# Block transposes on the vector engine in place of tensor-engine transposes for experts 1 to 14

### Which function is being tuned?

```python
def modulate(x, g, shift, scale):
    return rmsnorm(x, g) * (1.0 + scale) + shift

def ec_moe(h, router_w, w1, w3, w2):
    B, T, D = h.shape                         # D = 1024
    xt = h.reshape(B * T, D)
    cap = EC_FACTOR * (B * T) // N_EXPERTS    # T = 1024: 128 rows each; T = 128: 16 rows each
    aff = jax.nn.softmax((xt @ router_w).astype(jnp.float32), axis=-1)
    gate_vals, idx = lax.top_k(aff.T, cap)
    xe = xt[idx]
    hid = jax.nn.silu(jnp.einsum('ecd,edf->ecf', xe, w1)) * jnp.einsum('ecd,edf->ecf', xe, w3)
    ye = jnp.einsum('ecf,efd->ecd', hid, w2) * gate_vals[..., None]
    y = jnp.zeros_like(xt).at[idx.reshape(-1)].add(ye.reshape(-1, D).astype(xt.dtype))
    return y.reshape(B, T, D)

xp = xp + g2 * ec_moe(modulate(xp, norm2_g[l], sh2, sc2), router_w[l], exp_w1[l], exp_w3[l], exp_w2[l])
...
xs = xs + g2 * ec_moe(modulate(xs, norm2_g[l], sh2, sc2), router_w[l], exp_w1[l], exp_w3[l], exp_w2[l])
```

### What does the change do?

For experts 1 to 14 both groups of tensor-engine transposes are left out. Column p*8+k of a row now belongs to partition p of block k (weights, modulation and final gain are ordered to match). Each row is moved as four quarters of 256 values: partition 32c+i of quarter tile a holds quarter c of row 32a+i. The vector engine turns each quarter tile in 32x32 blocks, four operations for the rows (between hidden blocks 6 and 7) and four for the outputs, which are then scaled in place. GpSimd computes four columns of quarter indices with two operations and issues four loads and four additions in place of one and one; the list is loaded in four pieces. Expert 0's rows and outputs and expert 15's rows keep the old way.

```diff
+            def quarter_ids(dst, e, done):
+                pool.tensor_copy(ids, lists[:, bass.ds(e * 8, 8)].rearrange("p (a w) -> p a w", w=2)[:, :, 0]).then_inc(idx_set, 1)
+                pool.wait_ge(idx_set, done - 2)
+                pool.sem_inc(idx_set, 1)
+                pool.tensor_scalar(dst, ids, 4.0, quarter, ALU.mult, ALU.add).then_inc(idx_set, 1)
+            def expert_rows(e, x_rows=False, y_rows=False):
+                pool.wait_ge(list_in, listed(e + 1))
                 pool.wait_ge(ex_full, e + 1)
+                pool.wait_ge(xgl_in, fetched(e))
...
+                    quarter_ids(icur[:, 0:4], e + 1, e * 10 + 5)
...
-                pool.indirect_dma_start(out=xg, out_offset=None, in_=h2l_d, in_offset=bass.IndirectOffsetOnAxis(
-                    ap=icur[:, 0:1].bitcast(U32), axis=0)).then_inc(xgl_in, 16)
+                    for a in range(4):
+                        pool.indirect_dma_start(out=xq[:, a, :], out_offset=None, in_=h2q_d, in_offset=bass.IndirectOffsetOnAxis(
+                            ap=icur[:, a:a + 1].bitcast(U32), axis=0)).then_inc(xgl_in, 16)
                 scatter_list(e + 2)
...
+                    quarter_ids(icur[:, 4:8], e, e * 10 + 11)
...
-                pool.indirect_dma_start(out=accl_d, out_offset=bass.IndirectOffsetOnAxis(
-                    ap=icur[:, 1:2].bitcast(U32), axis=0), in_=ye, in_offset=None, compute_op=ALU.add).then_inc(sc_l, 16)
-                pool.wait_ge(sc_l, (e + 1) * 16)
+                    for a in range(4):
+                        pool.indirect_dma_start(out=accq_d, out_offset=bass.IndirectOffsetOnAxis(
+                            ap=icur[:, 4 + a:5 + a].bitcast(U32), axis=0), in_=yq[:, a, :], in_offset=None,
+                            compute_op=ALU.add).then_inc(sc_l, 16)
+                pool.wait_ge(sc_l, added(e))
                 pool.sem_inc(e_free, 1)
...
 # vector engine
+            def x_turned(e):
+                dve.wait_ge(xgl_in, fetched(e))
+                dve.wait_ge(ex_act, e)
+                for a in range(4):
+                    ins = v.transpose(xturn[:, :, 32 * a:32 * a + 32], xq[:, a, :].rearrange("p (j k) -> p k j", k=KD))
+                ins.then_inc(ex_full, 1)
...
                     v.tensor_tensor(hid[:, fb, :], sil[:, fb % 2, :], bk[2 + fb % 2][:, 0:SLOTS], ALU.mult)\
                         .then_inc(e_hid, 1)
+                    if fb == KD - 2 and not (is_first or is_last or x_rows):
+                        x_turned(e + 1)
...
+                dve.wait_ge(e_yA, e * 4 + 5)
+                dve.wait_ge(e_yD, e * 4 + 5)
+                for a in range(4):
+                    ins = v.transpose(yq[:, a, :].rearrange("p (j k) -> p k j", k=KD), yT[:, :, 32 * a:32 * a + 32])
+                ins.then_inc(e_ty, 1)
+                dve.wait_ge(e_ty, e + 1)
+                for a in range(2, 4):
+                    ins = v.tensor_scalar(yq[:, a, :], yq[:, a, :], gcur[:, a:a + 1], None, ALU.mult)
+                ins.then_inc(e_yeD, 1)
...
 # tensor engine
             for e in range(NE - 1):
                 hidden(e)
-                pe.wait_ge(xgl_in, (e + 2) * 16)
-                pe.wait_ge(e_yeA, e + 1)
-                pe.wait_ge(e_yeD, e + 1)
-                x_turn_latent(0, KD - 1)
-                pe.wait_ge(e_hid, e * KD + (KD + 2))
-                x_turn_latent(KD - 1, KD)
+                if e == NE - 2:
+                    pe.wait_ge(xgl_in, fetched(NE - 1))
+                    pe.wait_ge(e_yeA, e + 1)
+                    pe.wait_ge(e_yeD, e + 1)
+                    x_turn_latent(0, KD)
+                pe.wait_ge(e_hid, e * KD + (KD + 1))
                 second(e)
-                pe.wait_ge(ex_act, e + 2)
-                pe.wait_ge(ex_dve, e + 2)
-                pe.wait_ge(e_yA, e * 4 + 4)
-                pe.wait_ge(e_yD, e * 4 + 4)
-                y_turned(e)
+                if e == 0:
+                    pe.wait_ge(e_yA, e * 4 + 4)
+                    pe.wait_ge(e_yD, e * 4 + 4)
+                    y_turned(e)
```

More of the change, by code:

```diff
@@ L305, in hybrid_layer, with by_block, block_rows @@
         yT = view(R_E + 4352, KD, P)
+        xturn = view(R_E + 5376, KD, P)
+        xq, yq = view(R_E + 1024, 4, 256), view(R_E, 4, 256)
+        def by_block(ap):
+            return ap.rearrange("p (q k) -> p k q", k=KD)
+        def block_rows(ap):
+            return ap.rearrange("p (k q) -> p k q", q=P)
         gflat = gt[:, :, :].rearrange("p a b -> p (a b)")
@@ L325, in hybrid_layer @@
         pair, rank_i, acur = scrap(NL, 2), scrap(NL).bitcast(I32), scrap(NL)
[L326 to L329, removed]
+        gcur, quarter, ids = scrap(4), scrap(1), scrap(4)
+        lists = scrap(8 * NE)
+        icur = scrap(8).bitcast(I32)
         head_junk = view(R_S, 2, D)
@@ L465, in hybrid_layer, with listed, fetched, added @@
         block = ctx.enter_context(nc.Block())
+        def listed(e):
+            return 64 * e + 1 if not isinstance(e, int) or e < NE - 1 else 64 * (NE - 2) + 17
+        def fetched(e):
+            return 64 * e + 16 if not isinstance(e, int) or e < NE - 1 else 64 * (NE - 2) + 32
+        def added(e):
+            return 64 * e + 16
         UNITS = []
@@ L606, in _ @@
                     start_accumulator(i - 2)
-            w13 = [w.rearrange("e (k p) f -> e p k f", p=P) for w in (exp_w1, exp_w3)]
+            w13 = [w.rearrange("e (p k) f -> e p k f", p=P) for w in (exp_w1, exp_w3)]
             w2v = exp_w2.rearrange("e (k p) d -> e p k d", p=P)
@@ L637, in load_list @@
                 sp.wait_ge(list_sc, 16 * NL * e)
-                sp.dma_start(lists[:, 2 * e:2 * e + 2], list_d[0:P, :]).then_inc(list_in, 16)
+                if e == NE - 1:
+                    sp.dma_start(lists[:, 8 * e:8 * e + 2], list_d[0:P, :]).then_inc(list_in, 16)
+                    return
+                for c in range(4):
+                    sp.dma_start(lists[32 * c:32 * c + 32, 8 * e:8 * e + 8].rearrange("p (a w) -> p a w", w=2),
+                                 list_d[0:P, :].rearrange("(a i) w -> i a w", i=32)).then_inc(list_in, 16)
             sp.wait_ge(r_act, 5)
@@ L659, in _ @@
                     load_row(e + 2)
-            sp.wait_ge(sc_l, 16 * (NE - 1))
+            sp.wait_ge(sc_l, added(NE - 2))
             for i in range(1, NT):
@@ L676, in _ @@
             sp.wait_ge(acc_init, 16 * 2 * NL)
-            sp.wait_ge(sc_l, 16 * NE)
+            sp.wait_ge(sc_l, added(NE - 2) + 16)
             sp.wait_ge(out_done, 16 * (24 + 1))
@@ L863, in scatter_list @@
                         ap=rank_i[:, c:c + 1].bitcast(U32), axis=0), in_=pair[:, c, :], in_offset=None).then_inc(list_sc, 16)
+            for c in range(4):
+                link(pool.memset(quarter[32 * c:32 * c + 32, :], float(c)))
             pool.sem_inc(e_free, 1)
@@ L867, in _ @@
             scatter_list(1)
-            with pool.Fori(0, NE - 1) as e:
-                pool.wait_ge(list_in, e * 16 + 17)
-                pool.wait_ge(ex_full, e + 1)
-                pool.wait_ge(xgl_in, (e + 1) * 16)
-                pool.tensor_copy(icur[:, 0:1], list_ids[:, bass.ds(e * 2 + 2, 1)]).then_inc(idx_set, 1)
-                pool.wait_ge(idx_set, e * 6 + 3)
-                pool.sem_inc(idx_set, 1)
-                pool.indirect_dma_start(out=xg, out_offset=None, in_=h2l_d, in_offset=bass.IndirectOffsetOnAxis(
-                    ap=icur[:, 0:1].bitcast(U32), axis=0)).then_inc(xgl_in, 16)
-                scatter_list(e + 2)
-                pool.tensor_copy(icur[:, 1:2], list_ids[:, bass.ds(e * 2, 1)]).then_inc(idx_set, 1)
-                pool.wait_ge(idx_set, e * 6 + 7)
+            h2q_d, accq_d = (d.rearrange("t (c n) -> (t c) n", c=4) for d in (h2l_d, accl_d))
@@ new lines, in quarter_ids @@
+            def quarter_ids(dst, e, done):
[5 more added lines that the diff above has]
+                pool.wait_ge(list_in, listed(e + 1))
+                pool.wait_ge(ex_full, e + 1)
+                pool.wait_ge(xgl_in, fetched(e))
+                if x_rows:
+                    pool.tensor_copy(icur[:, 0:1], lists[:, 8 * e + 8:8 * e + 9]).then_inc(idx_set, 3)
+                else:
+                    quarter_ids(icur[:, 0:4], e + 1, e * 10 + 5)
+                pool.wait_ge(idx_set, e * 10 + 5)
+                pool.sem_inc(idx_set, 1)
+                if x_rows:
+                    pool.indirect_dma_start(out=xg, out_offset=None, in_=h2l_d, in_offset=bass.IndirectOffsetOnAxis(
+                        ap=icur[:, 0:1].bitcast(U32), axis=0)).then_inc(xgl_in, 16)
+                else:
+                    for a in range(4):
+                        pool.indirect_dma_start(out=xq[:, a, :], out_offset=None, in_=h2q_d, in_offset=bass.IndirectOffsetOnAxis(
+                            ap=icur[:, a:a + 1].bitcast(U32), axis=0)).then_inc(xgl_in, 16)
+                scatter_list(e + 2)
+                if y_rows:
+                    pool.tensor_copy(icur[:, 4:5], lists[:, 8 * e:8 * e + 1]).then_inc(idx_set, 3)
```

(93 more changed lines are left out.)

24 lines of the change are left out of this document (12 added, 12 removed).

### What did one profiled run look like?

One profiled execution on the slowest core, in us unless ns is written; L12 is line 12 of the kernel. 1 busy time (PEld: TensorE's weight loads), 2 busy tenths in 40 slices (PEclk: granted clock), 3 DMA queues, 4 the chain that ended last, 5 costly groups with the idle time before them and its releaser, 6 DMA issues. The chain is left out here.

```text
span 1646.5 us, 28564 instructions
## 1 busy us (share of the span) xinstructions
PE 1603.2 (97%) x11404; PEld 1399.5 (85%) x11404; DVE 661.4 (40%) x1745; ACT 399.2 (24%) x970; POOL 358.8 (22%) x444
## 2 busy tenths in 40 slices
PE   6999999999999899999989999999999999999998
PEld 5866866766668677788879999999999999999997
DVE  4001056775655744223463322333322333332334
ACT  5210114341222476311121111111111111111114
POOL 3000000015323633112112112222112222111222
PEclk9999999999999999999999999999999999999999
DMA  9303112233212677323189888888888988888884
GB/s 346 111 10 108 57 40 58 62 99 36 49 39 87 184 203 228 108 88 113 55 315 361 319 267 278 307 269 317 293 291 269 309 268 306 300 294 274 298 282 192
DMA packets 213708, 324.81 MB, mean 197 GB/s; under 512 B 29646, under 2 KB 102343, under 8 KB 213593
## 3 DMA queue, kind: packets, MB, share of 16 engines
q1 hardware_dynamic: 180665, 282.66, 48.8%
q0 software_dynamic: 8848, 17.44, 5.2%
q10 hardware_dynamic: 24080, 23.02, 5.0%
HBM read 294.38 MB, written 25.51 MB: 194 GB/s over the span
## 5 line engine op out<-in xcount | busy, mean ns | idle before, releaser
L1898 PE MATMUL psum<-arena 128*128 128x144 f32 x4096 | 505.7, 286 | 1.7 <-DVE arena L2531 1.7
L1898 PEld LDWEIGHTS psum<-arena 128*128 128x128 f32 x4096 | 502.7, 190 | 2.6 <-ACT arena L1289 1.9
L1908 PE MATMUL psum<-arena 128*128 128x144 f32 x2048 | 253.7, 286 | 0.0
L1908 PEld LDWEIGHTS psum<-arena 128*128 128x128 f32 x2048 | 251.8, 190 | 0.0
L1481 PE MATMUL psum<-arena 128*128 128x384 f32 x720 | 243.1, 493 | 0.0
L862 POOL DMA_INDIRECT expert_list<-gt x128 | 125.9, 984 | 458.1 <-DVE gt L2560 413.7
L2588 DVE TENSOR_TENSOR arena<-gt,psum 128x144 f32<-128x144 f32 x128 | 38.9, 304 | 443.4 <-PE psum L1898 422.3
L1481 PEld LDWEIGHTS psum<-arena 128*128 128x128 f32 x720 | 134.6, 191 | 90.2 <-issue 3.1
L2421 DVE SCALAR_TENSOR_TENSOR arena<-arena,gt 128x1024 f32<-128x1024 f32 x128 | 159.0, 1280 | 0.6 <-DMA arena<-affinity_rows 0.6
L1484 PE MATMUL psum<-arena 128*128 128x256 f32 (+2 forms) x784 | 146.4, 346 | 0.0
L1484 PEld LDWEIGHTS psum<-arena 128*128 128x128 f32 x784 | 129.4, 190 | 15.5 <-issue 1.7
(11 more groups left out here) (368 smaller groups left out, 1609.3 us busy)
## 6 DMA issues: line engine op xcount, KB each, us to landing
arena<-in_exp_w SPq DMA_DIRECT2D x96, 2048.0 KB, 11.6
arena<-in_ada_w SPq DMA_DIRECT2D x24, 1024.0 KB, 7.3
arena<-in_w_in SPq DMA_DIRECT2D x11, 1024.0 KB, 5.0
arena<-in_x_sample SPq DMA_DIRECT2D x16, 512.0 KB, 4.4
arena<-affinity_rows SPq DMA_DIRECT2D x16, 512.0 KB
arena<-m_decay_rows ACTq DMA_DIRECT2D x36, 128.0 KB, 3.2
arena<-decay_rows ACTq DMA_DIRECT2D x24, 192.0 KB, 3.7
out<-arena SPq DMA_DIRECT2D x9, 512.0 KB, 2.6
```

The lines of the kernel that those rows point to most:

```text
L1898: ins = mm(bank[:, 0:SLOTS], w[:, k, col], xeT[:, k, :], start=(k == 0), stop=(k == KD - 1))
L1908: ins = mm(bk[4 + db % 2][:, 0:SLOTS], wslot[4 + db // 4][:, k, (db % 4) * P:(db % 4) * P + P], hid[:, k, :], start=(k == 0), stop=(k == K ...
```

### How long did it take before?

| what | value |
|---|---|
| median of 3 runs | 1650.35 us (1648.54 to 1650.56) |
| profiled execution: its time, span | 1648.37 us, 1646.5 us |
| tensor engine busy, granted clock | 1603.2 us (97% of the span), 0.992 |
| vector, scalar, GpSimd busy | 661.4, 399.2, 358.8 us |
| L2601, vector pass of 128x128 out of PSUM | 350 ns each |
| DMA queues from 1000 to 1400 us, share of 16 engines' time | q1 (weights) 73.0%, q0 (GpSimd's indirect transfers) 11.8% |

### Faster or slower?

Change in run time: -1.1%.

| | before | after |
|---|---|---|
| median time | 1649.47 us (4 runs, 1648.54 to 1650.56) | 1630.78 us (4 runs, 1630.27 to 1632.30) |
| profiled execution: its time, span | 1648.37 us, 1646.5 us | 1631.10 us, 1629.3 us |
| tensor engine busy | 1603.2 us | 1580.3 us |
| vector, GpSimd busy | 661.4, 358.8 us | 716.6, 477.5 us |

The ratio is 0.9888, with a 95% interval of 0.9871 to 0.9905: 1.1% faster, 18.7 us.

The account below looks back on a forecast made before the run. The prediction took the tensor engine to bound the expert loop, busy 50.00 of 50.00 us. Removing 25.6 us of transposes would give 1624.7 us; with 4.2 us of waits given back it forecast 1629 us, range 1622 to 1652.

Parts of the forecast that it names:

- The transposes' worth: Tensor engine, experts 1 to 14: removing row (0.87 us) and output (0.96 us) transposes saves 14 times their sum, 25.6 us.
- Vector's block transposes: Vector engine, eight block transposes per expert: estimated at 0.3 to 0.7 us each, falling where that engine has room.
- GpSimd's chain: Additions, then row fetches: four each plus a doubled index operation and earlier hidden products use 11 to 12 us of 10.
- a loss of 4.2 us: Experts 1 to 14: a wait of 0 to 1 us each, 0.3 us on average, 4.2 us given back.
- The slower side: Late quarter additions and fetches make each expert wait over 2 us; at 3 us, about 1667 us; slower by over 0.2%: 0.17.

### Why the prediction held in its time and missed where the time was given back

The time forecast was 1629 us with a range of 1622 to 1652; measured were 1630.78 us, against 1649.47 before. The main cause of the gain is that the tensor engine, which had no gap in the expert loop, no longer runs 16 transposes per expert: with those transposes left out of the kernel before, and nothing put in their place, it took 1623.31 us against 1650.33, 27.0 us less, and a steady expert took 47.04 us, as in the changed kernel, against 48.95 before. With spare transposes put back into the changed kernel it took 1653.78 us, 3.5 us over the kernel before, so the moved and block-turned quarter rows bring nothing by themselves; they cost time.

- **The transposes' worth.** The forecast was 25.6 us, 14 times 1.83. With the transposes alone left out, experts 1 to 14 took 659.51 us in the trace against 685.27 before, 25.8 us less, and the 27.0 us of the medians have an interval of 24 to 30. Mechanism and size were right, though not each part of the sum: the steady expert gave 1.91 us, a little more than forecast, and the row transposes of expert 0 gave nothing, since the tensor engine waited for expert 1's rows in their place.
- **Vector's block transposes.** 0.3 to 0.7 us each were forecast; they took 0.61 us (rows) and 0.63 us (outputs). They delayed no tensor work in a steady expert, since vector stood idle for 3.6 us between the hidden blocks before.
- **GpSimd's chain.** Four additions and four fetches in place of one and one were forecast to use up 11 to 12 us, where the rows had 10 to spare. Rows that had landed some 21 us after the hidden products began (1067.3 - 1046.35) now landed 28.5 us after, 7.5 us later. The issues cost what was forecast, 5.7 us more for the additions and 3.9 us for the fetches, but the last of four was done sooner than the single one had been: the additions 5.0 us after the issue against 7.4 us (where the next list was waited for too), the fetch 6.0 against 7.5 us. Vector then takes 2.2 us to turn the rows, so the chain did use up the room: vector waited for the rows 0.5 to 2 us in most experts. That much is hidden, because the last hidden product is needed some 2 us later than the turning ends; more is not. The forecast spread a loss of 4.2 us evenly, 0.3 us for each expert. In fact experts 1 to 14 lost 2.1 us in all (661.62 against 659.51 us with the transposes alone left out), 1.6 us of it in the one expert whose additions landed 9.4 us after the last issue and 0.5 us in one with 7.1 us, where the others had 5 to 7.
- **The step that failed: expert 0 was taken for one like the others.** Of the 7.5 us between 1630.78 us and the 1623.31 us with the transposes alone left out, the traces put 5.7 into expert 0 (55.87 against 50.19 us). The list of expert 1 is scattered only while expert 0 runs, not from the expert before on, so its rows had no time to spare in the kernel before: the tensor engine already waited 0.70 us for them. They had been there 32.5 us after the hidden products began (881.93 - 849.45); with four pieces of the list and four fetches it was 36.2 us (885.89 - 849.74). Both engines that empty PSUM stood behind them, and the tensor engine waited 4.96 us inside the second products. The trace before had shown the 0.70 us wait; the prediction read only a steady expert.
- **The clock.** The granted clock had fallen to 0.50, the 1.2 GHz level, when the tensor engine went on, and the next six blocks took 14.4 us. With spare products in the wait it stayed at 1.00 and they took 12.2 us, so the standstill cost 2.2 us beyond itself. The Trainium skill, in "TensorE: Matmul & The Clock Gate" (What's actually happening), has an idle engine at 1.2 GHz and a busy one at 2.4 GHz; the trace agrees, with 0.50 after the wait of 4.96 us and 1.00 with the wait filled. The prediction had no such term.
- **The slower side.** The forecast's slower outcome, some 1667 us, was to need more than 2 us of waiting in each expert. No steady expert of the changed kernel came near. One expert did when the 4.96 us wait in expert 0 was filled with spare products: expert 6 waited 7.54 us, its last addition having landed 11.8 us after its issue, and the kernel took 1639.03 us. With one addition in place of four that wait was gone. Why the additions landed so late in that expert is open.

That the time came out 1.8 us from the forecast is in part luck: the 4.2 us that it took off for waits in the steady experts were twice what those lost, and stood for a part of the 5.7 us of expert 0, for which it had no term.

What is not settled is how to have the 7.5 us back. Fetching expert 1's rows whole took 1.7 us off expert 0 and 2.1 us off experts 1 to 14 in the trace, and nothing off the kernel (1630.43 us). Reading its list in one piece as well took off another 3.3 us in expert 0, and the kernel took 1632.32 us. Filling the wait and leaving out three of the four additions took away every later wait, and the kernel still took 1633.07 us. The stages ahead, which no edit touched, began expert 0 anywhere from 849.1 to 853.0 us in the eight profiles, nearly as much as was sought. So the split of the 7.5 us is read from one trace of each kernel, and no run has shown any part of it as time won; only the sum is measured as time.

On the late list, the Trainium skill says in "DMA: Bandwidth & Descriptors" (Specifications) that a transfer needs at least 512 B for line rate. No run here changes the size of the list's packets by itself; what the traces show is their number beside the wait. In the kernels that fetch expert 1's rows whole there were 816 packets under 512 B from 873 to 890 us and a wait of 3.29 us for these rows while the list was also read in four pieces, and 240 packets and a wait of 1.64 us when it was read in one piece only.

### What carries over to other kernels?

Work taken off an engine that has no gap is worth its full time, 1.91 us for each expert here, if what replaces it fits under that engine's remaining work; count the room of the chain that replaces it in every round of the loop, and the first round by itself, since its inputs may be made only then. A chain that has used up its room works on average and fails in single rounds: here some 2 us were left, additions that landed 9.4 us after their issue instead of 5 to 7 brought a wait of 1.2 us, and ones that landed 11.8 us after it, in the kernel with the filled wait, a wait of 7.5 us. A short standstill of the tensor engine is to be priced with the slower products behind it: 2.2 us behind a wait of 4.96 us here, 1.4 us behind one of 3.29 us, nothing behind waits of 1.64 and 0.70 us.

### What did the runs show of the hardware that was not expected?

- An indirect addition of 128 quarter rows of 1 KB took GpSimd 1.59 us to issue, one of 128 whole rows of 4 KB 1.62 us; a fetch took 0.98 and 1.02 us. A quarter of the bytes made the issue only 2 to 3% shorter, so four quarters cost nearly four times one. All of these had 128 rows, so that the issue goes by the number of rows is not shown.
- Vector's 32x32 block transpose of a 128x256 tile of 32-bit values took 0.61 to 0.63 us, against 0.35 us for scaling a tile of the same shape in place.
- The same chain of four additions landed 5 to 7 us after its last issue in most experts and 9.4 and 11.8 us after it in expert 6 of two kernels, the changed one and the one with the filled wait. In both, GpSimd's first addition there was issued 1.88 us after the index operation instead of 0.82; with spare transposes in the loop that gap was there too (1.89 us) and the landing was 6.3 us, so the gap alone is not the cause.
